# Layer 2's projections as plain fp32 matmuls, with no split of weights or activations

## The chip, the cores and the metric

The kernel runs on all 8 cores of one Trainium2 chip. Each core works on its own columns (frames) with its own copy of all weights, and no core talks to another. The metric is the device time of the slowest core in microseconds (us). The profile shows one execution of the program, on core 5, the slowest of its 8 cores (1266.6 to 1282.4 us).

## The reference

One inference step of a two-layer streaming encoder over a 528-frame prompt (16 learned frames and 512 given) and 64 frames of a running stream, all in fp32. Per layer:

```python
xn = rmsnorm(x, norm1_g)
q, k, v, sc_b, sc_c, sc_h, cf_a, cf_gate, gate_pre = jnp.split(xn @ w_in, IN_SPLITS, axis=-1)
y_attn = attend(rotary(q), rotary(k), v, sinks) @ w_attn_out        # sliding window, GQA
y_sc = (sc_b * causal_dwconv(sc_c * sc_h, sc_hist, w3)) @ w_sc_out   # width 3
glu = cf_a * sigmoid(cf_gate)
y_cf = silu(layernorm(causal_dwconv(glu, cf_hist, w31))) @ w_cf_out  # width 31
x = x + (g_attn * y_attn + g_sc * y_sc + g_cf * y_cf) @ w_o
h = causal_dwconv(rmsnorm(x, norm2_g) @ w_up, ffn_hist, w3)
hg, hu = jnp.split(h, 2, axis=-1)
x = x + (silu(hg) * hu) @ w_down
```

A final RMSNorm follows; the new keys, values and convolution states are outputs too. D_MODEL is 1024, D_FF 2816.

## The kernel before, in words

Channels lie on the 128 partitions, frames along the free dimension. All weights are cut into **panels** of 128 partitions by 8 tiles of 128 columns (512 KB each, 174 per layer, the d16 panels hold 6 useful tiles). One panel gives 128 output channels: TensorE loops over the 8 tiles k and adds into one PSUM bank; three banks are used in turn (`BANKS`). The order of all work is written out once, in `schedule()`, as a list of steps that every engine walks through in the same order; semaphores named by step hold the engines together, and each engine does its part strictly in that order.

The panels of a layer, in order: 16 for the GLU (`cg`, `ca`; sigmoid gate and value), `k`, `v`, 8 `q`; then attention `unit` steps (40 in layer 1, 16 in layer 2) with the 24 short-convolution panels (`sc`, `sh`, `sb`) between them; `ga`/`wa`, `gs`/`ws`, `gc`/`wc` (gate pre-activation and branch output, 16 panels each); 8 `wo`; then for three groups of 8, 8 and 6 hidden tiles the up-projection panels `ug`/`uu` and 8 down-projection panels (`d0`, `d8`, `d16`). Layer 1 works on up to 448 columns (258 in most panels), layer 2 on 78 in most panels (76 in the down-projections, 80 in `sc`/`sh`, 136 in the GLU, 256 in `k` and `v`).

**Split operands.** A matmul of type fp32r takes fewer passes than one of fp32, with fewer bits. To keep fp32 precision, weights and activations are split in two fp32r halves. For every panel ScalarE writes `w_hi` from `w_raw` (`weights_hi`, line 581), and VectorE (line 805) or, for every third panel of some kinds, GpSimd (line 428) writes `w_lo = w_raw - w_hi`, three or four panels ahead of TensorE (`following`, `AHEAD`). Four slots each hold raw, hi and lo panels (`RAWS`, `WS`), and the load of panel p waits for the lowering of panel p-4. Activations are split likewise: ScalarE writes the hi part, VectorE the lo part (lines 707 and 1004 after a norm, 1034 before `gs`, `gc`, `wo`, 586 and 819 for each FFN product). In layer 1 each tile takes three matmuls (lines 479 to 481: hi·hi, hi·lo, lo·hi). In layer 2 (`doubled`) it takes two: hi and lo columns of the activations are streamed as one moving operand of 2 x 128 (2 x 136 in the GLU) columns against `w_hi` (line 476) and against `w_lo` (line 477), and VectorE adds the two halves of the bank into `halves_sum` (line 845) before anything else reads the product. The 31-tap depthwise convolution is shared: VectorE does four channel tiles (line 813), spread over panel steps; GpSimd does the other four in one run (lines 417 to 424) that begins once the first four GLU tiles are there.

In each up-projection panel a last plain fp32 matmul with the identity adds two columns of state (line 485). Plain fp32 matmuls are also the column sums with a matrix of ones: of squares (line 497), of the convolution's output for the layernorm (line 504) and of its squares (line 511). The profile shows each plain fp32 matmul as two weight loads and two matmul records.

Of the kernel before, what the change touches and what calls it, by code (L numbers as in the profile page):

```python
# [19 lines left out]
F32 = mybir.dt.float32  # L20
# [45 lines left out]
RAWS, WS, AHEAD = 4, 4, 3  # L66
BANKS = 3
# [3 lines left out]
COMBS = 4  # L71
FULL_RATE = 256
# [106 lines left out]
def encoder(nc, at, weights, xt, vecs, consts, trig, masks, types, sinks, xmask, sel, kcache, vcache, ck, cv,  # L179
# [5 lines left out]

    S = Signals(nc, ctx, at)
# [5 lines left out]
    xn, branch = sb("xn_hi_lo", [128, KT, 2, XW[0]], F32R), sb("branch_hi_lo", [128, KT, 2, MAIN[0]], F32R)  # L192
# [3 lines left out]
    comb = sb("halves_sum", [128, COMBS, GLU_N[1]])  # L196

# [6 lines left out]
    raw = sb("w_raw", [128, RAWS, KT * 128])  # L204
    wh, wl = sb("w_hi", [128, WS, KT * 128], F32R), sb("w_lo", [128, WS, KT * 128], F32R)
# [54 lines left out]
    def operand(l, kind):  # L260

        if kind in ("cg", "ca"):
            n = GLU_N[l]
        elif kind in ("k", "v"):
            return xn, 0, KV_N[l], KT, (l, 1)
        elif kind in ("sc", "sh"):
            n = SC_N[l]
        elif kind in ("wa", "ws", "wc", "wo"):
            return branch, B0[l], MAIN[l], KT, (l, {"wa": "attn", "ws": "sc", "wc": "cf", "wo": "mix"}[kind])
        elif kind[0] == "d":  # L270
            return branch, B0[l] + S_H, MAIN[l] - S_H, dict(THIRDS)[int(kind[1:])], (l, kind)
# [41 lines left out]
    def doubled(l, kind):  # L313
        return l > 0 and kind not in ("k", "v")

    def emptied(p):

        l, kind, m = PANEL_LIST[p]
        return ("halves", p) if doubled(l, kind) else used(p)

    def product(l, kind, p, n):

        return (comb[:, p % COMBS, 0:n], ("halves", p)) if doubled(l, kind) else (PS[:, p % BANKS, 0:n], ("panel", p))

# [45 lines left out]
    def _(sp):  # L370
# [4 lines left out]
        for p in range(RAWS):  # L375
            sp.dma_start(raw[:, p, :], weights[p, :, :]).then_inc(*up(f"raw_in{p}", p, 16))
# [10 lines left out]
    def _(pool):  # L387
# [5 lines left out]
        for step, l, a, b, *p in STEPS:  # L393
# [60 lines left out]
    def _(pe):  # L454
        started = set()
        for step, l, a, b, *rest in STEPS:
            if step == "panel":
                p = rest[0]
                rhs, c0, n, nk, src = operand(l, a)
                both = doubled(l, a)  # L460
                w = max(n, FULL_RATE // 2) if both else n
                pe.wait_ge(*upto(*lowered(p)))
                if p >= BANKS:
                    pe.wait_ge(*upto(*emptied(p - BANKS)))
                out = PS[:, p % BANKS, 0:2 * w].rearrange("p (h n) -> p h n", h=2) if both else PS[:, p % BANKS, 0:n]
                for k in range(nk):
                    if src not in started and a == "wa":
                        pe.wait_ge(*upto("out_lo", (l, len(BLOCKS[l]) - 1, 1)))
                    elif src not in started:
                        pe.wait_ge(*upto("operand_lo", (src, k)))  # L470
                    ch = slice(128 * k, 128 * k + 128)
                    x = slice(c0 + n - w, c0 + n)
                    last = k == nk - 1 and a not in ("ug", "uu")
                    if both:
# [3 lines left out]
                    else:
                        T.matmul(out, wh[:, p % WS, ch], rhs[:, k, 0, x], start=k == 0, stop=False)  # L479
                        T.matmul(out, wh[:, p % WS, ch], rhs[:, k, 1, x], start=False, stop=False)  # L480
                        end = T.matmul(out, wl[:, p % WS, ch], rhs[:, k, 0, x], start=False, stop=last)  # L481
# [16 lines left out]
            elif step == "ln":  # L498
                n = CF_OUT[l]
                if a == 0:  # L500
                    pe.wait_ge(*upto("out_lo", (l, len(BLOCKS[l]) - 1, 1)))
# [18 lines left out]
            elif step == "unit":  # L520
# [39 lines left out]
                if n >= 0 and n % 4 == 3:  # L560
# [4 lines left out]
                    if blk or kv:  # L565
                        pe.wait_ge(*upto("out_lo", (l, blk - (kv == 0), 1 - kv)))
# [9 lines left out]
    def _(act):  # L576
        def weights_hi(p):
            act.wait_ge(*upto(f"raw_in{p % RAWS}", p))
            if p >= WS:
                act.wait_ge(*upto("panel", p - WS))  # L580
            A.activation(wh[:, p % WS, :], raw[:, p % RAWS, :], ACT.Copy).then_inc(*up("w_hi", p))  # L581
# [6 lines left out]
        def following(p):  # L588
            if p + AHEAD + 1 < DEPTH * PANELS:
# [3 lines left out]
        for step, l, a, b, *rest in STEPS:  # L593
            if step == "panel":
# [3 lines left out]
                n = operand(l, a)[2]  # L598
# [692 lines left out]
```

## Time and profile before

| what | value |
|---|---|
| median of 3 runs (lowest to highest) | 1283.78 us (1281.73 to 1333.58) |
| span of the profiled execution, core 5 | 1282.4 us |
| span of the eight cores in it | 1266.6 to 1282.4 us |
| mean granted TensorE clock, core 5 | 0.921 of 2.4 GHz |
| busy: TensorE, VectorE, ScalarE, GpSimd | 1098.0, 899.3, 632.8, 619.8 us |
| layer 1, layer 2 (from its first panel to the last column sum) | up to 746.8 us, 746.8 to 1270 us |

The profile page gives no time of its own for the profiled execution beyond the span; the median of the runs lies 1.4 us above it. How to read it: a busy share is an average over stages with different limits, so the table by stage is read first, then single rows. In a row of the timeline the second number is how long the record lasts; matmuls are pipelined and their records overlap, so the pace of a stream is the distance between two starts. A row "x12" merges 12 records; its length is from the first start to the last end.

### The profile page before, as it was taken

What the parts mean: (1) busy time and instruction counts of PE and PEld (TensorE: products, weight loads), DVE (VectorE), ACT (ScalarE), POOL (GpSimd) and SP (SyncE); (2) the same over time, 40 slices, a digit from 0 to 9 for tenths busy, and PEclk for the clock granted to TensorE, in tenths of its full rate; (3) what the DMA queues carried; (4) which work ended last, traced back from release to release, by engine and by line L of the source; (5) the groups of instructions that cost most, each with busy time, mean ns of one, the idle gap of its engine ahead of it and who ended that gap; (6) DMA issues with size and microseconds to landing.
All of it is one profiled execution on the core that took longest, in us unless ns stands there. A gap on an engine that the chain in (4) does not pass through costs nothing.

```text
span 1282.4 us, 21139 instructions; the slowest of 8 cores (1266.6 to 1282.4 us)
## 1 busy us (share of the span) xinstructions
PE 1098.0 (86%) x7712; PEld 992.8 (77%) x7712; DVE 899.3 (70%) x1722; ACT 632.8 (49%) x1231; POOL 619.8 (48%) x589
## 2 busy tenths in 40 slices
PE   4997899999979888999999679699987777878774
PEld 1997667768878887999999569577876776878774
DVE  3559646648984455766748979887896676878784
ACT  4434445554345544644535355466544654545452
POOL 1099999999600221222222516988894232232322
PEclk8899889989989898999999779899998788989897
DMA  8443322223563453545545427444467463566660
GB/s 230 123 157 116 99 67 83 83 66 115 139 176 107 146 165 116 156 157 167 177 157 175 149 67 252 142 146 135 149 212 191 130 215 132 183 196 197 199 197 27
DMA packets 52492, 189.02 MB, mean 147 GB/s; under 512 B 6358, under 2 KB 6673, under 8 KB 52388
## 3 DMA queue, kind: packets, MB, share of 16 engines
q1 hardware_dynamic: 51268, 185.45, 46.6%
q0 software_dynamic: 1120, 2.21, 0.6%
q8 instruction: 62, 1.02, 0.3%
q14 instruction: 42, 0.34, 0.1%
HBM read 186.70 MB, written 1.06 MB: 146 GB/s over the span
## 4 chain that ended last, share of the span: by engine, by line
PE 49%; DVE 22%; POOL 14%; issue 5%; ACT 5%; DMA 4%; SPq 0%; POOLq 0%; DVEq 0%; ACTq 0%
PE ps L479 12%; PE ps L480 11%; PE ps L481 11%; POOL tap_products L421 7%; POOL acc_short L424 6%; DVE w_lo L805 6%; PE ps L476 4%; PE ps L477 4%; DMA w_raw<-in_weights 2%; DVE acc_short L813 2%; DVE tmp L954 2%; PE ps L571 2%; ACT w_hi L581 2%; PE ps L547 1%; DMA frame_mask<-in_xmask 1%
## 5 line engine op out<-in xcount | busy, mean ns | idle before, releaser
L581 ACT ACTIVATE w_hi<-w_raw 128x1024 fp32r<-128x1024 f32 x348 | 364.8, 1053 | 206.1 <-PE ps L481 135.7
L428 POOL TENSOR_TENSOR w_lo<-w_raw,w_hi 128x1024 fp32r<-128x1024 f32 x67 | 168.2, 2510 | 544.6 <-ACT w_hi L581 544.6
L805 DVE TENSOR_TENSOR w_lo<-w_raw,w_hi 128x1024 fp32r<-128x1024 f32 x281 | 348.3, 1240 | 98.6 <-ACT w_hi L581 97.7
L479 PE MATMUL ps<-xn_hi_lo,w_hi 128*128 128x258 f32 (+4 forms) x960 | 287.4, 299 | 18.3 <-DVE xn_hi_lo L1004 15.7
L480 PE MATMUL ps<-xn_hi_lo,w_hi 128*128 128x258 f32 (+4 forms) x960 | 278.8, 290 | 0.0
L481 PE MATMUL ps<-xn_hi_lo,w_lo 128*128 128x258 f32 (+4 forms) x960 | 277.4, 289 | 0.0
L476 PE MATMUL ps<-xn_hi_lo,w_hi 128*128 128x256 f32 (+1 forms) x928 | 243.3, 299 | 25.1 <-DVE xn_hi_lo L1004 10.3
L421 POOL TENSOR_SCALAR tap_products<-glu,vec 128x258 f32<-128x258 f32 (+1 forms) x240 | 243.1, 1013 | 0.0
L477 PE MATMUL ps<-xn_hi_lo,w_lo 128*128 128x256 f32 (+1 forms) x928 | 234.3, 289 | 0.0
L476 PEld LDWEIGHTS ps<-xn_hi_lo,w_hi 128*128 128x128 f32 x928 | 182.2, 196 | 36.4 <-issue 19.0
L479 PEld LDWEIGHTS ps<-xn_hi_lo,w_hi 128*128 128x128 f32 x960 | 185.8, 194 | 30.8 <-issue 24.0
L424 POOL TENSOR_TENSOR acc_short<-acc_short,tap_products 128x258 f32<-128x258 f32 (+1 forms) x240 | 187.5, 781 | 36.2 <-POOL tap_products L421 1.2
L480 PEld LDWEIGHTS ps<-xn_hi_lo,w_hi 128*128 128x128 f32 x960 | 186.5, 194 | 0.3
L481 PEld LDWEIGHTS ps<-xn_hi_lo,w_lo 128*128 128x128 f32 x960 | 186.4, 194 | 0.3
L477 PEld LDWEIGHTS ps<-xn_hi_lo,w_lo 128*128 128x128 f32 x928 | 182.8, 197 | 0.0
L476 PE MATMUL ps<-branch_hi_lo,w_hi 128*128 128x256 f32 x432 | 120.3, 311 | 39.7 <-DVE branch_hi_lo L1034 18.4
L479 PE MATMUL ps<-branch_hi_lo,w_hi 128*128 128x258 f32 (+1 forms) x432 | 128.9, 298 | 24.0 <-DVE branch_hi_lo L1034 16.4
L480 PE MATMUL ps<-branch_hi_lo,w_hi 128*128 128x258 f32 (+1 forms) x432 | 126.4, 293 | 0.0
L481 PE MATMUL ps<-branch_hi_lo,w_lo 128*128 128x258 f32 (+1 forms) x432 | 125.7, 291 | 0.0
L476 PEld LDWEIGHTS ps<-branch_hi_lo,w_hi 128*128 128x128 f32 x432 | 91.2, 211 | 42.5 <-DVE branch_hi_lo L819 18.8
L477 PE MATMUL ps<-branch_hi_lo,w_lo 128*128 128x256 f32 x432 | 116.9, 302 | 0.0
L813 DVE SCALAR_TENSOR_TENSOR acc_short<-glu,vec,acc_short 128x258 f32<-128x258 f32 (+1 forms) x240 | 110.4, 505 | 0.0
(143 smaller groups left out, 1548.9 us busy)
## 6 DMA issues: line engine op xcount, KB each, us to landing
w_raw<-in_weights SPq DMA_DIRECT2D x348, 512.0 KB, 4.2
x_layer<-in_xt SPq DMA_DIRECT2D x4, 448.0 KB, 10.2
vec<-in_vecs SPq DMA_DIRECT2D x1, 808.0 KB, 17.3
cos_sin<-in_trig POOLq DMA_DIRECT2D x1, 448.0 KB, 10.4
cos_sin<-in_trig POOLq DMA_DIRECT2D x1, 392.0 KB, 3.6
out_y<-x_layer POOLq DMA_DIRECT2D x8, 39.0 KB, 1.8
out_cf_out<-glu POOLq DMA_DIRECT2D x2, 120.0 KB, 7.7
frame_mask<-in_xmask SPq DMA_DIRECT2D x1, 168.0 KB, 17.1
```

What stands on the lines that cost most here:

```text
L421: GP.tensor_scalar(part, src, w, None, ALU.mult).then_inc(*up("tap_part", (l, m, k)))
L424: GP.tensor_tensor(dst, dst, part, ALU.add).then_inc(*up("tap_late", (l, m, k)))
L428: GP.tensor_tensor(wl[:, q % WS, :], raw[:, q % RAWS, :], f(wh[:, q % WS, :]), ALU.subtract).then_inc(*up(*lowered(q)))
L476: T.matmul(out, wh[:, p % WS, ch], rhs[:, k, :, x], start=k == 0, stop=False)
L477: end = T.matmul(out, wl[:, p % WS, ch], rhs[:, k, :, x], start=False, stop=last)
L479: T.matmul(out, wh[:, p % WS, ch], rhs[:, k, 0, x], start=k == 0, stop=False)
L480: T.matmul(out, wh[:, p % WS, ch], rhs[:, k, 1, x], start=False, stop=False)
L481: end = T.matmul(out, wl[:, p % WS, ch], rhs[:, k, 0, x], start=False, stop=last)
L571: end = T.matmul(PS[r, B_OUT, :], vals[0:w, r], PT[0:w, j, :], start=j == 0, stop=j == len(tiles) - 1)
L581: A.activation(wh[:, p % WS, :], raw[:, p % RAWS, :], ACT.Copy).then_inc(*up("w_hi", p))
L805: V.tensor_tensor(wl[:, p % WS, :], raw[:, p % RAWS, :], f(wh[:, p % WS, :]), ALU.subtract).then_inc(*up("w_lo", p))
L813: inst = V.scalar_tensor_tensor(dst, src, col(l, "cfw", m * CF_K + k), dst, ALU.mult, ALU.add)
```

## The change

In layer 2 every projection becomes one plain fp32 matmul per tile, straight from the loaded panel and from unsplit activations. The stored weights and activations of layer 1 are untouched.

```diff
+SLOTS = RAWS + 2 * WS
-COMBS = 4
-FULL_RATE = 256
...
+def slot_of(p):
+
+    if p < PANELS:
+        return p % RAWS
+    first = [p0 % RAWS for p0 in range(PANELS - RAWS, PANELS)]
+    order = first + [at + s for s in first for at in (RAWS, RAWS + WS)]
+    return order[(p - PANELS) % SLOTS]
...
-    raw = sb("w_raw", [128, RAWS, KT * 128])
-    wh, wl = sb("w_hi", [128, WS, KT * 128], F32R), sb("w_lo", [128, WS, KT * 128], F32R)
+    wslot = sb("w_slots", [128, SLOTS, KT * 128])
+    raw = wslot[:, 0:RAWS, :]
...
+    def slot_free(p):
+
+        if p < PANELS:
+            return lowered(p - RAWS)
+        i = p - PANELS
+        if i < RAWS:
+            return lowered(PANELS - RAWS + i)
+        if i < SLOTS:
+            return "panel", PANELS - RAWS + (i - RAWS) // 2
+        return "panel", p - SLOTS
...
         for p in range(RAWS, DEPTH * PANELS):
-            sp.wait_ge(*upto(*lowered(p - RAWS)))
-            sp.dma_start(raw[:, p % RAWS, :], weights[p, :, :]).then_inc(*up(f"raw_in{p % RAWS}", p, 16))
+            i, w = slot_of(p), width(p)
+            sp.wait_ge(*upto(*slot_free(p)))
+            sp.dma_start(wslot[:, i, 0:w], weights[p, :, 0:w]).then_inc(*up(f"w_in{i}", p, 16))
...
+                    if l:
+
+                        if src not in started:
+                            pe.wait_ge(*upto(*whole_ready(a, k)))
+                        end = T.matmul(out, wslot[:, slot_of(p), ch], whole(a, k), start=k == 0, stop=last)
+                        continue
-                    if both:
-
-                        T.matmul(out, wh[:, p % WS, ch], rhs[:, k, :, x], start=k == 0, stop=False)
-                        end = T.matmul(out, wl[:, p % WS, ch], rhs[:, k, :, x], start=False, stop=last)
...
+                if l:
+                    for m in range(KT):
+                        V.scalar_tensor_tensor(xw[:, m, XW[l] - n:XW[l]], norm_src(l, a, m), col(l, g, m), rstd[:, 0:n], ALU.mult, ALU.mult).then_inc(*up("operand", ((l, a), m)))
+                    continue
...
-                    halves = PS[:, p % BANKS, 0:2 * w].rearrange("p (h n) -> p n h", h=2)
-                    V.tensor_reduce(ps, halves[:, w - n:w, :], AX.X, ALU.add).then_inc(*up("halves", p))
```

`slot_free` is the new condition for a load: a panel of layer 2 is loaded once TensorE has finished with the panel 12 places earlier. `width` cuts the loads and the lowering of the d16 panels from 1024 to 768 columns, in both layers. In layer 2 the lowering (581, 805, 428), the halves' sum (845), and every activation split (707, 1004, 586, 819, 774, 1034, 1025) go away; normalised tiles are written by one VectorE operation each, and FFN products, attention outputs and the layernorm's SiLU are written straight to where TensorE reads them.

TensorE, the last up-projection panel of layer 2 and the start of its d16 panels. Before:

```order
L485 MATMUL ps<-vec,con 128x2
L476 MATMUL ps<-xn_hi_lo,w_hi 128x256
L477 MATMUL ps<-xn_hi_lo,w_lo 128x256
...
L485 MATMUL ps<-vec,con 128x2
L476 MATMUL ps<-branch_hi_lo,w_hi 128x256
L477 MATMUL ps<-branch_hi_lo,w_lo 128x256
```

and now:

```order
L542 MATMUL ps<-vec,con 128x2
L530 MATMUL ps<-xn_whole,w_slots 128x78 x8
L542 MATMUL ps<-vec,con 128x2
L530 MATMUL ps<-branch_whole,w_slots 128x76 x12
L554 MATMUL ps<-squares,con 128x78
```

Sixteen fp32r matmuls of 256 columns per panel have become eight plain ones of 78.

VectorE, one pair of up-projection panels of layer 2 (946 and 948 are the two convolution taps, 954 the product). Before:

```order
L845 TENSOR_REDUCE halves_sum<-ps 128x78
L805 TENSOR_TENSOR w_lo<-w_raw,w_hi 128x1024
L946 SCALAR_TENSOR_TENSOR tmp<-halves_sum,vec,tmp 128x76
L948 SCALAR_TENSOR_TENSOR tmp<-halves_sum,vec,tmp 128x76
L845 TENSOR_REDUCE halves_sum<-ps 128x78
L946 SCALAR_TENSOR_TENSOR tmp<-halves_sum,vec,tmp 128x76
L948 SCALAR_TENSOR_TENSOR tmp<-halves_sum,vec,tmp 128x76
L954 TENSOR_TENSOR tmp<-tmp 128x76
L819 TENSOR_TENSOR branch_hi_lo<-tmp,branch_hi_lo 128x76
```

and now:

```order
L1007 SCALAR_TENSOR_TENSOR tmp<-ps,vec,tmp 128x76
L1009 SCALAR_TENSOR_TENSOR tmp<-ps,vec,tmp 128x76
L1007 SCALAR_TENSOR_TENSOR tmp<-ps,vec,tmp 128x76
L1009 SCALAR_TENSOR_TENSOR tmp<-ps,vec,tmp 128x76
L1015 TENSOR_TENSOR branch_whole<-tmp 128x76
```

The sums of halves, the lowering of weights and the split of the product are gone; the taps read PSUM directly.

## Rows read from the trace of the kernel before

**Rows 1.** The profile page, its first line: span and instructions.

```profile
span 1282.4 us, 21139 instructions; the slowest of 8 cores (1266.6 to 1282.4 us)
```

**Rows 2.** Stages of layer 2, by panels: cg, q, sc, ga, gs4, wc, ug, end.

```profile
core 5: us, PE busy (x) PEld busy (x) DVE busy (x) ACT busy (x) POOL busy (x), PEclk, DMA share, GB/s
747.00:793.00 46.00, 43.94 (x304) 41.64 (x305) 40.60 (x71) 23.95 (x32) 19.25 (x13) 0.88 0.56 178
793.00:822.50 29.50, 18.84 (x137) 16.64 (x136) 26.90 (x88) 13.50 (x23) 26.45 (x38) 0.89 0.57 188
822.50:914.40 91.90, 89.55 (x533) 67.69 (x532) 70.70 (x172) 54.99 (x115) 82.25 (x130) 0.96 0.41 133
914.40:975.20 60.80, 52.15 (x401) 49.63 (x401) 57.49 (x136) 30.59 (x46) 55.47 (x69) 0.97 0.66 199
975.20:1012.70 37.50, 23.54 (x163) 22.40 (x162) 18.31 (x44) 21.14 (x41) 5.07 (x5) 0.79 0.52 136
1012.70:1080.70 68.00, 51.77 (x385) 50.08 (x385) 50.59 (x99) 34.02 (x64) 19.52 (x8) 0.90 0.60 193
1080.70:1269.20 188.50, 153.58 (x1157) 150.29 (x1158) 147.03 (x284) 96.82 (x210) 53.87 (x23) 0.91 0.55 171
1269.20:1282.40 13.20, 0.75 (x6) 0.45 (x4) 3.21 (x12) 1.88 (x3) 4.31 (x8) 0.66 0.08 24
```

**Rows 3.** Timeline, TensorE: two records of a split panel at full clock (start, length).

```profile
976.24 0.28 PE L476 MATMUL ps<-xn_hi_lo,w_hi 128*128 128x256 f32 x1
976.36 0.28 PE L477 MATMUL ps<-xn_hi_lo,w_lo 128*128 128x256 f32 x1
```

**Rows 4.** Timeline, weight loads of plain fp32 matmuls: 106, 258 and 2 columns.

```profile
970.85 1.42 PEld L504 LDWEIGHTS ps<-acc_short,con 128*128 128x128 f32 x12
...
382.17 3.36 PEld L504 LDWEIGHTS ps<-acc_short,con 128*128 128x128 f32 x16
...
1240.02 0.31 PEld L485 LDWEIGHTS ps<-vec,con 128*128 128x128 f32 x2
```

**Rows 5.** Timeline, weight loads of a split panel at half clock.

```profile
994.13 0.33 PEld L476 LDWEIGHTS ps<-xn_hi_lo,w_hi 128*128 128x128 f32 x1
994.35 0.33 PEld L477 LDWEIGHTS ps<-xn_hi_lo,w_lo 128*128 128x128 f32 x1
...
994.99 0.33 PEld L476 LDWEIGHTS ps<-xn_hi_lo,w_hi 128*128 128x128 f32 x1
```

**Rows 6.** Windows around two falls of the clock; columns as in rows 2.

```profile
990.20:993.60 3.40, 3.36 (x13) 2.58 (x13) 0.00 (x0) 2.02 (x7) 0.00 (x0) 0.50 0.07 29
993.60:997.00 3.40, 3.40 (x18) 3.40 (x18) 0.00 (x0) 2.61 (x3) 0.00 (x0) 0.50 0.00 0
997.00:1000.40 3.40, 3.40 (x30) 3.40 (x30) 2.52 (x4) 2.33 (x3) 0.00 (x0) 1.00 0.12 24
...
1075.50:1082.30 6.80, 2.06 (x9) 1.94 (x10) 4.50 (x16) 4.48 (x10) 0.00 (x0) 0.75 0.24 77
```

**Rows 7.** Weight lowering, groups of 747 to 1270 us; then one lowering before layer 2.

```profile
L805 DVE TENSOR_TENSOR w_lo<-w_raw,w_hi 128x1024 fp32r<-128x1024 f32 x136 | 167.1, 1229 | 11.3 <-ACT w_hi L581 10.4
L428 POOL TENSOR_TENSOR w_lo<-w_raw,w_hi 128x1024 fp32r<-128x1024 f32 x35 | 85.1, 2431 | 247.4 <-ACT w_hi L581 247.4
...
726.46 2.77 DVE L805 TENSOR_TENSOR w_lo<-w_raw,w_hi 128x1024 fp32r<-128x1024 f32 x1
```

**Rows 8.** GpSimd's taps of layer 2, groups; then one tap beside no lowering.

```profile
L421 POOL TENSOR_SCALAR tap_products<-glu,vec 128x106 f32<-128x106 f32 x120 | 95.0, 791 | 0.0
L424 POOL TENSOR_TENSOR acc_short<-acc_short,tap_products 128x106 f32<-128x106 f32 x120 | 76.9, 641 | 18.1 <-POOL tap_products L421 0.6
...
899.26 0.55 POOL L421 TENSOR_SCALAR tap_products<-glu,vec 128x106 f32<-128x106 f32 x1
```

**Rows 9.** Timeline: the first attention unit of layer 2 on TensorE.

```profile
819.96 0.55 PE L545 MATMUL ps<-sinks 2*128 2x1 f32 x2 [8.50 <-DVE q_then_merged L893]
```

**Rows 10.** Windows at the start, DMA queues full; columns as in rows 2.

```profile
12.00:16.00 4.00, 4.00 (x6) 1.70 (x6) 0.00 (x0) 1.18 (x3) 0.00 (x0) 1.00 1.01 345
20.00:24.00 4.00, 0.00 (x0) 0.00 (x0) 2.89 (x3) 3.96 (x5) 0.00 (x0) 1.00 0.94 250
```

More of the change, by code:

```diff
@@ L184, in sb, with over @@
         return ctx.enter_context(nc.sbuf_tensor(name, shape, dt))
+    def over(start, name, shape, dt):
+        return nc.alloc_sbuf_tensor_at(name, shape, dt, offset=start)
     S = Signals(nc, ctx, at)
@@ L264, in operand @@
         elif kind in ("k", "v"):
-            return xn, 0, KV_N[l], KT, (l, 1)
+            return 0, KV_N[l], KT, (l, 1)
         elif kind in ("sc", "sh"):
@@ L306, in pool_lowers, with width, out_done @@
         l, kind, _ = PANEL_LIST[p]
-        return p > AHEAD and p % 3 == 2 and (kind in ("gc", "wc", "wo", "ug", "uu") or kind[0] == "d" or l > 0 and kind in ("cg", "ca"))
+        return l == 0 and p > AHEAD and p % 3 == 2 and (kind in ("gc", "wc", "wo", "ug", "uu") or kind[0] == "d")
     def lowered(p):
         return ("w_lo_pool" if pool_lowers(p) else "w_lo"), p
[L313 to L323, printed above, removed]
+    def width(p):
+        return 128 * tiles_in(PANEL_LIST[p][1])
+    def slot_free(p):
[7 more added lines that the diff above has]
+        return "panel", p - SLOTS
+    def out_done(l, blk, kv):
+        return ("out_hi" if l else "out_lo"), (l, blk, kv)
     def used(p):
@@ L458, in _ @@
                 p = rest[0]
[L459 to L462, printed above, removed]
+                c0, n, nk, src = operand(l, a)
+                if l == 0:
+                    pe.wait_ge(*upto(*lowered(p)))
+                else:
+                    pe.wait_ge(*upto(f"w_in{slot_of(p)}", p))
                 if p >= BANKS:
-                    pe.wait_ge(*upto(*emptied(p - BANKS)))
@@ L465, in _ @@
-                out = PS[:, p % BANKS, 0:2 * w].rearrange("p (h n) -> p h n", h=2) if both else PS[:, p % BANKS, 0:n]
+                    pe.wait_ge(*upto(*used(p - BANKS)))
+                out = PS[:, p % BANKS, 0:n]
+                rhs = branch if a in ("wa", "ws", "wc", "wo") or a[0] == "d" else xn
                 for k in range(nk):
+                    ch = slice(128 * k, 128 * k + 128)
+                    x = slice(c0, c0 + n)
+                    last = k == nk - 1 and a not in ("ug", "uu")
+                    if l:
[3 more added lines that the diff above has]
+                        continue
@@ L467, in _ @@
                     if src not in started and a == "wa":
-                        pe.wait_ge(*upto("out_lo", (l, len(BLOCKS[l]) - 1, 1)))
+                        pe.wait_ge(*upto(*out_done(l, len(BLOCKS[l]) - 1, 1)))
                     elif src not in started:
                         pe.wait_ge(*upto("operand_lo", (src, k)))
-                    ch = slice(128 * k, 128 * k + 128)
-                    x = slice(c0 + n - w, c0 + n)
-                    last = k == nk - 1 and a not in ("ug", "uu")
@@ L474, in _ @@
-                    if both:
-                        T.matmul(out, wh[:, p % WS, ch], rhs[:, k, :, x], start=k == 0, stop=False)
-                        end = T.matmul(out, wl[:, p % WS, ch], rhs[:, k, :, x], start=False, stop=last)
[L478 to L481, printed above, removed]
+                    T.matmul(out, wh[:, p % WS, ch], rhs[:, k, 0, x], start=k == 0, stop=False)
@@ L482, in _ @@
+                    T.matmul(out, wh[:, p % WS, ch], rhs[:, k, 1, x], start=False, stop=False)
+                    end = T.matmul(out, wl[:, p % WS, ch], rhs[:, k, 0, x], start=False, stop=last)
                 if a in ("ug", "uu"):
                     m = b + FT * (a == "uu")
-                    end = T.matmul(PS[:, p % BANKS, w - 66:w - 64], ident, col(l, "ffg", m * S_H, S_H), start=False, stop=True)
+                    end = T.matmul(PS[:, p % BANKS, n - 66:n - 64], ident, col(l, "ffg", m * S_H, S_H), start=False, stop=True)
@@ L588, in following @@
         def following(p):
-            if p + AHEAD + 1 < DEPTH * PANELS:
+            if p + AHEAD + 1 < PANELS:
                 weights_hi(p + AHEAD + 1)
@@ L597, in _ @@
                     product_hi(*late.pop())
-                n = operand(l, a)[2]
-                ps, there = product(l, a, p, n)
+                n = operand(l, a)[1]
+                ps, there = PS[:, p % BANKS, 0:n], ("panel", p)
                 free = used(p)
@@ L670, in _ @@
                         A.activation(g, g, ACT.Silu).then_inc(*up("ff_silu", (l, b)))
-                        late.append((l, b))
+                        if l == 0:
+                            late.append((l, b))
                 if a not in ("sh", "ug", "uu"):
@@ L821, in following @@
         def following(p):
-            if p + AHEAD < DEPTH * PANELS and not pool_lowers(p + AHEAD):
+            if p + AHEAD < PANELS and not pool_lowers(p + AHEAD):
                 weights_lo(p + AHEAD)
@@ L1016, in _ @@
                 n = a - LAG - 1
-                if n >= 0 and n % 4 == 3:
+                if l == 0 and n >= 0 and n % 4 == 3:
                     blk, u = divmod(n, UNITS)
@@ L1025, in _ @@
                     V.tensor_tensor(bl[r, :, c], src, f(bh[r, :, c]), ALU.subtract).then_inc(*up("out_lo", (l, blk, kv)))
-            elif step == "split":
+            elif step == "split" and l == 0:
                 for m in range(KT):
```

98 lines of the change are left out of this document (67 added, 31 removed).

## The prediction, made before the result was known

> **What bounds the kernel now.** I read the span first [rows 1], then the table by stage [rows 2], then the pace of single records. Layer 1 (to 747 us) is touched only at its end, so the question is the 535 us after it. In rows 2 no engine bounds layer 2 throughout. TensorE's column is full only in the attention stage (89.55 of 91.90 us). In the q stage it is busy for 18.84 of 29.50 us and waits 8.50 us at one go for VectorE's rotary work [rows 9]. In the ga/wa stage VectorE is full (57.49 of 60.80). In the FFN both lie near 80% (153.58 and 147.03 of 188.50), because they take turns: VectorE lowers weights, adds halves, and so releases the next panel late. The lowering alone holds VectorE 167.1 us and GpSimd 85.1 us [rows 7]. The last thing to read is the column PEclk: the granted TensorE clock is 0.79 to 0.97 by stage. It has two levels, 1.00 (2.4 GHz) and 0.50 (1.2 GHz), and falls where TensorE stands still; I come back to this, since my forecast hangs on it.
>
> **TensorE's new pace.** Split records start 0.12 us apart [rows 3], more exactly 0.118, so a panel (16 records) takes 1.89 us. A plain fp32 matmul is two passes. With 106 columns twelve passes have their loads 0.112 us apart ((1.42 - 0.19)/11), with 258 columns 0.211 us ((3.36 - 0.19)/15), with 2 columns about 0.12 us [rows 4]. So below some 136 columns the weight load sets the pace, and streaming 78 columns (0.211/258 us each) fills only 0.064 of each 0.112 us. A panel then takes 16 x 0.112 = 1.79 us: the change takes only 0.1 us, 5%, from TensorE's own work; k and v (256 columns) grow from 2.86 to 3.4 us each. All other gain must come from waits. At half clock loads are 0.215 us apart ((994.99 - 994.13)/4) [rows 5], 0.213 over many, and a panel takes 16 x 0.213 = 3.41 us, split or plain.
>
> **What the removed work is worth.** With lowering, halves and splits gone, VectorE and ScalarE have slack everywhere but in the q stage, and TensorE's stream is the bound. The last lowerings of layer 1's end (2.77 us [rows 7] and one of 1.2), the narrower d16 lowering, and one operation per normalised tile instead of three bring the first panel of layer 2 from 746.8 to about 740.3. GpSimd's taps start some 20 us earlier and lose their slow neighbour: a product takes 0.55 us alone against 0.79 on average [rows 8]; 172 us of taps become about 120, and end before TensorE needs them. Loads: 12 slots hold some 21 us of work, so the four-slot loop of load, hi, lo is gone. At the start, with the queues full, a core got 250 to 345 GB/s [rows 10], 299 on average over 20 us, or 1.75 us per 512 KB panel; TensorE asks for one per 1.79 us at best. I cost loads at nothing: the slots and every pause of TensorE cover them; without that cover, at 250 GB/s, they would take 2.1 us a panel, 0.3 us more on some 110 panels, 33 us.
>
> **The clock.** At 990.2 to 993.6 TensorE's records are busy 3.36 of 3.40 us with plain fp32 passes of 106 columns, and the clock stays at 0.50; it is back at 1.00 after the next 3.4 us, filled by split records of 256 columns, which at half clock stream without a pause (256/1.2 GHz = 0.213 us, their whole distance) [rows 6]. Every return of the clock in layer 2 comes behind such a stream (or behind 136- or 272-column and 512-column attention work). After the change most panels offer nothing like it: at half clock 78 columns x 2 passes stream 0.130 of every 0.213 us, thinner than the 106-column row. So I take it that once the clock has fallen it stays down through 78-column panels. It falls where TensorE waits, and the change leaves the waits that have no cover: the layernorm's chain of squares (line 511) and the norm before the FFN, where TensorE was busy 2.06 of 6.80 us and the clock fell [rows 6]. The Trainium skill says otherwise, TensorE: Matmul & The Clock Gate, Part 1: the throttled state is the default, and keeping the engine busy releases it; the plain stream has no gaps, so by that rule the clock would come back each time. It would make the sum below 1148 instead of 1330.
>
> **The sum**, stage by stage against rows 2, full clock / my forecast:
> - start: 740.3 / 740.3.
> - GLU, k, v (before 46): first panel paced by 8 norm tiles 5.0, 15 x 1.83, 6.8 for k and v, 3 at half clock: 42 / 42. (136 columns stream without a pause, so here the clock returns.)
> - q (29.5): VectorE bound, some 2.1 us a panel: 21 / 21.
> - attention (91.9): 24 x 0.1 us and a few stalls off: 84 / 104. The wait before it lets the clock fall, and until the first 512-column products, 8 panels (1.63 us each more) and 6 units (1 us each more) run at half clock.
> - ga, wa, first gs, ws (60.8): 24 x 1.79 + 1.8: 44.6 / 44.6.
> - layernorm to gc (37.5): 9 panels and the squares: 23 / 30 (4 panels before the squares at full clock, 5 behind them at half).
> - wc, wo (68): 23 panels; 47 / 23 x 3.41 + 3 (squares) + 4 (norm) = 85.5.
> - FFN (188.5): 44 panels of 18 passes and 176 down-projection matmuls; at full clock 88.3 + 39.3 + 5 = 132 / at half 44 x 18 x 0.213 + 352 x 0.213 + 3 = 247.5.
> - end (13.2): 13 / 13.
>
> Sums: 1147 and 1328. The median of the runs shown lies 1.4 us above the profiled span, so 1148 and 1330. The gains of the middle stages (some 30 us) are given back by 59 us in the FFN and 17 in wc/wo.
>
> **Rivals.**
> 1. The clock returns in the plain stream, as the cited rule has it: 1148, faster by 10.6%. For it: nowhere in this trace does a long gapless stream as thin as 78 columns run at half clock, so the 106-column stretch, whose passes come in pairs that wait for ScalarE, is the nearest row, not the same case. Against it: that stretch is busy by its records. Chance 0.25, with loads as the next limit (up to 1180).
> 2. The clock falls only at the norm before the FFN, or comes back in parts: panels from gs6 to wo stay at full clock, 28 x 1.63 + 1.6 = 47 us less: 1283, no change. For it: the pairs of squares may follow each other fast enough at full clock. Against: in rows 2 that stage has 0.79. Chance 0.12.
> 3. The attention and ga/wa stages stay at half clock as well: 24 x 1.63 = 39 us more: 1369, and up to 1410. The clock must fall once behind the last 512-column product, for which one stalled panel may do. Chance 0.13.
> 4. That the change does not do what it says I exclude: the order of instructions shows eight plain matmuls per panel and no lowering in layer 2.
>
> **The numbers.** My forecast (half clock from the squares to the end) has 0.50, at 1330, its own range 1290 to 1350: the bounds are the attention stage (84 to 110) and the five panels around the squares. The two sides: slower from the point at which more than half of the FFN runs at half clock together with wc/wo; faster if neither does. A measurement of this kernel can tell about 2%, 26 us. Faster by over 2% (under 1258): rival 1 and a little of 2, 0.27. Within 2%: most of rival 2 and the low end of the forecast, 0.15. Slower: 0.58. The range 1143 to 1368 leaves out the far side of rivals 1 and 3, under 0.2 together.
>
> **What would show it.** Right: PEclk at or near 0.50 from the squares to the end, load distances of 0.213 us in ug/uu, an FFN of 240 to 250 us with VectorE under half busy, and TensorE waiting for almost nothing. The q wait down from 8.5 to about 4 us. GpSimd's taps done before TensorE reaches the layernorm's column sum (line 504 before). Wrong: PEclk near 1.00 in the FFN, with 0.112 us between loads (rival 1); or waits of TensorE on panel loads of more than a few us in all, which my zero for the loads excludes; or passes of 78 columns at full clock clearly longer than 0.112 us.

## The result

The changed kernel takes 1325.82 us (median of 4 runs, 1325.48 to 1326.6), the kernel before 1282.76 us (4 runs): a ratio of 1.0351, 95% interval 1.0331 to 1.037. It is 3.5% slower. The forecast was 1330 us. (In some runs the cores of one die were granted a lower clock than the others: medians here are of all runs, ratios leave such runs out, and where too few remained no ratio is given.) The page of its profiled execution (1326.6 us, core 5) begins so:

```profile
span 1324.3 us, 20105 instructions; the slowest of 8 cores (1312.2 to 1324.5 us)
PE 1226.9 (93%) x7696; PEld 1129.2 (85%) x7696; DVE 612.4 (46%) x1338; ACT 442.3 (33%) x995; POOL 465.9 (35%) x553
PEclk8898879999898998999998895699955555555555
```

VectorE lost 287 us of work against before (612.4 for 899.3) and ScalarE 190, and the kernel is longer. The last row is the granted clock in 40 slices: the last eleven, and all of the FFN, are at 5, that is at 1.2 GHz. By stage (columns: length, busy us and records of TensorE, its weight loads, VectorE, ScalarE, GpSimd, then granted clock, DMA share, GB/s), with the stages as in [rows 2] (GLU with k and v; q; attention; ga to gs3; gs4 to gc7 split at wc; FFN; end):

```profile
739.00:778.70 39.70, 39.70 (x288) 38.68 (x289) 9.11 (x38) 2.66 (x9) 18.23 (x37) 0.93 0.73 226
778.70:798.50 19.80, 17.14 (x136) 15.51 (x134) 15.10 (x69) 4.59 (x14) 17.19 (x36) 0.94 0.73 240
798.50:905.60 107.10, 107.10 (x532) 79.88 (x531) 35.44 (x124) 33.21 (x91) 84.59 (x176) 0.76 0.36 114
905.60:950.40 44.80, 44.80 (x402) 44.79 (x402) 17.66 (x75) 5.49 (x14) 0.00 (x0) 1.00 0.96 278
950.40:980.00 29.60, 28.15 (x163) 27.34 (x161) 5.36 (x24) 14.31 (x34) 0.00 (x0) 0.66 0.49 173
980.00:1064.90 84.90, 82.39 (x385) 82.00 (x385) 8.99 (x37) 6.40 (x18) 0.00 (x0) 0.50 0.45 149
1064.90:1312.50 247.60, 247.29 (x1158) 247.08 (x1158) 40.20 (x149) 23.90 (x119) 0.54 (x1) 0.50 0.36 115
1312.50:1324.30 11.80, 0.71 (x2) 0.50 (x2) 2.41 (x9) 1.72 (x3) 4.31 (x8) 0.50 0.09 27
```

Read the FFN's row first: TensorE's records fill 247.29 of 247.60 us, VectorE works 40.20 us, and the clock is 0.50 throughout. TensorE waits for nobody, and its own records fill the stage. The ga to gs3 row holds the same kind of panels at 1.00: there 24 panels take 44.80 us, 1.87 each with the column sum between them. All that TensorE waited for from the first panel of layer 2 on, the 4.4 us wait ahead of that panel included:

```profile
PE ps L530 <- DVE xn_whole L1054: 6.4, 2, 4.4
PE ps L602 <- DVE q_then_merged L954: 2.7, 1, 2.7
PE ps L568 <- ACT squares L848: 1.4, 2, 1.2
PE ps L554 <- ACT squares L749: 0.9, 2, 0.5
```

11.4 us in all, none of it for a load of weights. Where the clock fell, on TensorE (start, length, wait before):

```profile
955.70 1.95 PE L530 MATMUL ps<-acc_short,w_slots 128*128 128x78 f32 x16
958.85 0.66 PE L568 MATMUL ps<-squares,con 128*128 128x106 f32 x4 [1.20 <-ACT squares L848]
959.74 3.43 PE L568 MATMUL ps<-squares,con 128*128 128x106 f32 x12 [0.22 <-ACT squares L848]
962.96 3.57 PE L530 MATMUL ps<-xn_whole,w_slots 128*128 128x78 f32 x16
966.33 3.62 PE L530 MATMUL ps<-acc_short,w_slots 128*128 128x78 f32 x16
```

The panel at 955.70 takes 1.95 us, the one at 966.33 takes 3.62. Between them lie a wait of 1.20 us and one of 0.22. The two are panels of the same kind and differ only in the clock. From 959.9 us it is 0.50 to the end of the program, 364 us, with hardly a gap in TensorE's records up to 1312 us. The other stretch at 0.50 begins behind the q wait (2.7 us) and lies in the attention stage:

```profile
959.90:1324.30 364.40, 350.48 (x1636) 349.13 (x1636) 54.57 (x205) 44.42 (x167) 4.85 (x9) 0.50 0.37 121
796.10:850.70 54.60, 54.60 (x184) 39.86 (x184) 13.90 (x46) 11.70 (x32) 47.34 (x100) 0.50 0.24 81
```

| stage | before | forecast | after | padded (below) |
|---|---|---|---|---|
| first panel of layer 2 at | 746.8 | 740.3 | 738.9 | 734.9 |
| GLU, k, v | 46.0 | 42 | 39.8 | 39.8 |
| q | 29.5 | 21 | 19.8 | 19.9 |
| attention | 91.9 | 104 | 107.1 | 85.6 |
| ga to gs3 | 60.8 | 44.6 | 44.8 | 44.7 |
| gs4 to gc | 37.5 | 30 | 29.6 | 26.6 |
| wc, wo | 68.0 | 85.5 | 84.9 | 48.5 |
| FFN | 188.5 | 247.5 | 247.6 | 132.6 |
| end | 13.2 | 13 | 11.8 | 11.7 |

### The profile page after: what moved, and what is told of

It reads as the page before. It is cut to its first block, busy times and chain, and to the rows that moved or that the text cites. A ratio compares the mean times of both kernels' runs of the same rounds, so it can differ in the third digit from the quotient of the medians.

```text
span 1324.3 us, 20105 instructions; the slowest of 8 cores (1312.2 to 1324.5 us)
## 1 busy us (share of the span) xinstructions
PE 1226.9 (93%) x7696; PEld 1129.2 (85%) x7696; DVE 612.4 (46%) x1338; ACT 442.3 (33%) x995; POOL 465.9 (35%) x553
## 4 chain that ended last, share of the span: by engine, by line
PE 81%; DVE 11%; ACT 2%; DMA 2%; issue 2%; SPq 0%; POOL 0%; ACTq 0%; DVEq 0%; POOLq 0%
PE ps L530 36%; PE ps L536 11%; PE ps L537 11%; PE ps L538 10%; PE ps L628 3%; DVE acc_short L884 3%; PE ps L604 3%; DVE w_lo L876 2%; PE ps L614 2%; PE ps L542 1%; DMA frame_mask<-in_xmask 1%; PE ps L602 1%; PE ps L554 1%; PE ps L603 1%; DMA w_slots<-in_weights 1%
## 5 line engine op out<-in xcount | busy, mean ns | idle before, releaser
L530 PE MATMUL ps<-xn_whole,w_slots 128*128 128x78 f32 (+3 forms) x1888 | 338.3, 357 | 6.4 <-DVE xn_whole L1054 6.4
L530 PEld LDWEIGHTS ps<-xn_whole,w_slots 128*128 128x128 f32 x1888 | 327.4, 267 | 14.3 <-issue 13.2
L536 PE MATMUL ps<-xn_hi_lo,w_hi 128*128 128x258 f32 (+3 forms) x944 | 283.2, 300 | 20.0 <-DVE xn_hi_lo L1071 17.8
L537 PE MATMUL ps<-xn_hi_lo,w_hi 128*128 128x258 f32 (+3 forms) x944 | 274.2, 291 | 0.0
L538 PE MATMUL ps<-xn_hi_lo,w_lo 128*128 128x258 f32 (+3 forms) x944 | 274.1, 290 | 0.0
L639 ACT ACTIVATE w_hi<-w_slots 128x1024 fp32r<-128x1024 f32 (+1 forms) x174 | 182.2, 1048 | 148.1 <-PE ps L538 132.9
L876 DVE TENSOR_TENSOR w_lo<-w_slots,w_hi 128x1024 fp32r<-128x1024 f32 (+1 forms) x143 | 175.3, 1226 | 86.2 <-ACT w_hi L639 85.9
L536 PEld LDWEIGHTS ps<-xn_hi_lo,w_hi 128*128 128x128 f32 x944 | 183.2, 194 | 31.7 <-issue 25.4
L537 PEld LDWEIGHTS ps<-xn_hi_lo,w_hi 128*128 128x128 f32 x944 | 183.8, 195 | 0.3
L538 PEld LDWEIGHTS ps<-xn_hi_lo,w_lo 128*128 128x128 f32 x944 | 183.0, 194 | 0.2
L530 PE MATMUL ps<-branch_whole,w_slots 128*128 128x76 f32 (+1 forms) x608 | 121.7, 390 | 0.0
L530 PEld LDWEIGHTS ps<-branch_whole,w_slots 128*128 128x128 f32 x608 | 119.4, 303 | 0.0
L536 PEld LDWEIGHTS ps<-branch_hi_lo,w_hi 128*128 128x128 f32 x432 | 85.7, 198 | 24.2 <-issue 11.7
```

The source lines that it names most:

```text
L530: end = T.matmul(out, wslot[:, slot_of(p), ch], whole(a, k), start=k == 0, stop=last)
L639: A.activation(wh[:, p % WS, 0:w], raw[:, p % RAWS, 0:w], ACT.Copy).then_inc(*up("w_hi", p))
L876: V.tensor_tensor(wl[:, p % WS, 0:w], raw[:, p % RAWS, 0:w], f(wh[:, p % WS, 0:w]), ALU.subtract).then_inc(*up("w_lo", p))
```

## Experiments: what holds the clock down

Four kernels were run on one chip, on which the kernel before took 1290.25 us (7 runs); ratios are to that. The changed kernel was not run there, but the second of the four, which adds only a thin filler to it, comes to nearly its ratio (1.0354 for 1.0351).

**A wide burst ahead of the FFN.** Eight plain matmuls of 512 columns, whose results nobody reads, stand ahead of the first up-projection panel, where TensorE waits for the norm:

```diff
                 out = PS[:, p % BANKS, 0:n]
+                if (l, a, b) == (1, 'ug', 0):
+                    for _ in range(8):
+                        T.matmul(PS[:, p % BANKS, 0:512], ident, vec[:, 0:512], start=True, stop=True)
```

> The changed kernel with 8 extra plain fp32 matmuls of 512 columns (results thrown away) on TensorE ahead of the first up-projection panel of layer 2, in the wait for the norm. Theory (the thin 78-column stream holds a full clock but does not bring it back): the granted clock goes from 0.50 to 1.00 right behind them and the FFN stage shrinks from 247.6 us towards 132; about 1325.8 - 115.6 + 5 = 1215 us if nothing lets it fall again, up to 1270 if a wait at the d panels does. Rival A (a plain fp32 stream of 78 columns is run at half clock whatever came before, or the level is set by something outside TensorE's recent work): FFN stays at 247 us, total 1330. Rival B (the FFN would be bound by panel loads as soon as the clock is back): clock 1.00, but TensorE waits for loads and the stage lies above 150 us.

Measured: 1222.36 us, ratio 0.9475 (0.9439 to 0.9512). The burst on TensorE, the first panels behind it, and then the windows before, during and after it:

```profile
1072.39 8.43 PE L523 MATMUL ps<-vec,con 128*128 128x512 f32 x16
1080.65 1.91 PE L533 MATMUL ps<-xn_whole,w_slots 128*128 128x78 f32 x16
```

```profile
1071.50:1075.00 3.50, 3.12 (x5) 1.60 (x6) 1.49 (x6) 1.88 (x3) 0.00 (x0) 0.50 0.48 150
1075.00:1080.70 5.70, 5.70 (x15) 2.56 (x14) 0.95 (x5) 0.00 (x0) 0.00 (x0) 0.99 0.01 3
1080.70:1210.30 129.60, 129.30 (x1157) 129.14 (x1155) 38.41 (x140) 23.69 (x118) 0.55 (x1) 1.00 0.68 220
```

The FFN's 1157 records are those of the changed kernel (1158), column for column, and take 129.60 us instead of 247. The clock rose inside the burst and stayed up through 129.6 us of the thin stream, a wait of 0.3 us included. So here the thin stream keeps whichever level it finds. That 0.3 us, for a product of VectorE at a down-projection, is the only wait of the stage: neither loads nor VectorE become the bound at twice the pace.

**A thin burst in the same place**, 16 matmuls of 78 columns:

```diff
+                    for _ in range(16):
+                        T.matmul(PS[:, p % BANKS, 0:78], ident, vec[:, 0:78], start=True, stop=True)
```

> The same place, but 16 extra matmuls of 78 columns, which last as long at half clock (16 x 0.427 = 6.8 us). Theory (it is columns streamed and not the lack of gaps that brings the clock back): still 0.50 to the end, about 1325.8 + 5 = 1331 us. Rival (TensorE only has to be kept from standing still before the FFN): as the wide burst, 1215 to 1270 us.

Measured: 1334.94 us (2 runs), ratio 1.0354 (1.0303 to 1.0406). The filler and the panel behind it:

```profile
1063.79 7.04 PE L523 MATMUL ps<-vec,con 128*128 128x78 f32 x32
1070.62 3.62 PE L533 MATMUL ps<-xn_whole,w_slots 128*128 128x78 f32 x16
```

The FFN behind it:

```profile
1070.60:1318.00 247.40, 247.26 (x1160) 247.05 (x1159) 38.88 (x142) 23.62 (x118) 0.55 (x1) 0.50 0.35 115
```

7 us of records without a gap, but the panel still takes 3.62 us, and the clock stays 0.50. So it was not enough to fill the wait: with the same operands in the same place, 512 columns per matmul brought the clock back and 78 did not.

**Padding.** Instead of a burst, the matmuls themselves stream 128 columns. The extra ones are old data to the left (for `wo` to the right) of the operand; readers take their columns from behind them in the bank. First in the FFN alone, then in every panel of layer 2 that has fewer than 128:

```diff
+    def pads(l, kind):
+        n = operand(l, kind)[1]
+        if l == 0 or n >= 128 or not (kind in KINDS or kind[0] == "d" and "d" in KINDS):
+            return 0, 0
+        return (0, 128 - n) if kind == "wo" else (128 - n, 0)
...
-        return xw[:, k, c0:c0 + n]
+        return xw[:, k, c0 - e:c0 + n]
...
-                out = PS[:, p % BANKS, 0:n]
+                out = PS[:, p % BANKS, 0:e + n + f_]
```

> The changed kernel with every up- and down-projection matmul of layer 2 streaming 128 columns instead of 78 or 76 (the extra columns are old data, their products are read by nobody; GpSimd sets 1 tile of padding once). Theory: the clock returns within the first panels of the FFN, and at full clock 128 columns (0.107 us) still fit under the 0.112 us between loads, so the FFN takes 132 to 140 us: total 1210 to 1222 us. Rival A (clock set otherwise): at half clock 128 columns take 0.213 us, so 1326 us, no change. Rival B (more columns are just more work): slower than 1326 us.

Measured: 1218.82 us, ratio 0.9452 (0.9407 to 0.9497). The first 7 us of the FFN and the rest:

```profile
1070.40:1077.50 7.10, 7.10 (x46) 7.10 (x47) 2.40 (x11) 1.32 (x5) 0.00 (x0) 0.71 0.23 73
1077.50:1204.00 126.50, 125.24 (x1117) 124.74 (x1115) 37.78 (x139) 23.39 (x116) 0.54 (x1) 1.00 0.71 222
```

The clock is back 4 us into the stage.

> The same padding to 128 columns in every panel of layer 2 that has fewer (q, sc, sh, sb, ga to wc, wo and the FFN). Theory: PEclk near 1.00 in all stages but for a few us behind each wait; attention stage 84 to 90 us, squares to wc 23, wc and wo 47, FFN 132: total 1148 to 1165 us. If the attention stage stays at 107 us though its clock is up, its 3 us over the forecast are not the clock's. Rival: as for the FFN alone, 1326 us or more.

Measured: 1160.11 us, ratio 0.9004 (0.897 to 0.9039). Run once more on another chip, with more rounds:

> The padded kernel again, unchanged, for comparison on the same chip and in more rounds: ratio to before 0.897 to 0.904 as the first time.

Measured: 1146.38 us (5 runs), before 1280.06 us on the same chip, ratio 0.8959 (0.8936 to 0.8982), just below the 0.897 expected. Its stages, core 6 (columns as above):

```profile
794.60:880.20 85.60, 85.60 (x533) 64.31 (x532) 35.78 (x124) 33.24 (x91) 73.88 (x155) 0.97 0.48 145
880.20:924.90 44.70, 44.70 (x401) 44.70 (x401) 18.21 (x75) 5.45 (x14) 11.32 (x22) 1.00 0.90 239
924.90:951.50 26.60, 20.59 (x162) 19.63 (x160) 5.12 (x23) 14.27 (x35) 0.00 (x0) 0.89 0.80 271
951.50:1000.00 48.50, 45.45 (x385) 45.21 (x385) 9.28 (x38) 6.20 (x18) 0.00 (x0) 0.95 0.77 250
1000.00:1132.60 132.60, 131.63 (x1159) 131.28 (x1160) 40.17 (x149) 24.05 (x120) 0.54 (x1) 0.99 0.67 215
```

The ga to gs3 stage, whose clock was up anyway, takes 44.7 us with 128 columns and 44.8 with 78: at full clock the padding costs nothing that shows. The stages that had run at half clock shrink: attention by 21.5 us, gs4 to gc by 3.0, wc and wo by 36.4, the FFN by 115. With about 64% more columns streamed in the padded panels (128 for 78) the program is some 13% shorter than the changed kernel (the two ratios, 0.8959/1.0351 = 0.866; the kernels ran on different chips).

## Experiments: what lets it fall

**Filling one wait.** The changed kernel, with three wide matmuls in the 1.2 us wait ahead of the squares:

```diff
                         if m == 0:
+                            if l:
+                                nxt = PANELS + PANEL_LIST[PANELS:].index((1, "gs", 6))
+                                pe.wait_ge(*upto(*used(nxt - BANKS)))
+                                for _ in range(3):
+                                    T.matmul(PS[:, nxt % BANKS, 0:512], ident, vec[:, 0:512], start=True, stop=True)
                             pe.wait_ge(*upto("ln_mean", l))
```

> The changed kernel (78 columns) with 3 plain matmuls of 512 columns, results thrown away, in TensorE's 1.2 us wait ahead of the layernorm's squares. Theory (it is that wait in a thin stream which lets the clock fall, and nothing else takes it down until the norm before the FFN): clock 1.00 from the squares to the last wo panel, about 8 + 25.6 + 16 = 50 us less, 1276 us, FFN still 247 us. Rival (the 0.2 us pauses between the pairs of squares let it fall anyway): 1326 us.

Measured: 1326.64 us (2 runs), ratio 1.0239 (1.0097 to 1.0382), an interval too wide to tell it from the changed kernel's. The windows of core 4 say what happened: from the squares, from gs6, a pause, wc and wo, the FFN.

```profile
957.00:970.40 13.40, 12.74 (x93) 10.79 (x92) 2.40 (x12) 3.32 (x12) 0.00 (x0) 1.00 0.73 242
970.40:979.30 8.90, 8.90 (x82) 8.88 (x80) 2.73 (x11) 6.42 (x13) 0.00 (x0) 1.00 0.55 149
979.30:983.80 4.50, 0.13 (x2) 0.00 (x0) 0.00 (x0) 4.47 (x12) 0.00 (x0) 0.86 0.80 289
983.80:1068.80 85.00, 82.46 (x384) 82.09 (x385) 9.22 (x38) 6.21 (x18) 0.00 (x0) 0.50 0.45 143
```

The theory (1276 us) missed. Its rival has the time (1326 us) but not the reason. The clock did survive the squares, the 0.2 us pauses between their pairs included. But the five panels behind them, now twice as fast, caught up with ScalarE, and TensorE stood for 4.4 us ahead of the first wc panel. There the clock fell, and wc to wo and the FFN took 85.0 and 248.2 us, for 84.9 and 247.6 in the changed kernel. At half clock this wait does not exist (it is in no row of the changed kernel): the slow stream covered it. A stream that cannot bring its clock back loses it, until wide work comes, at the first wait that lets it fall.

**What the 4.4 us wait is for.** The same stretch on ScalarE:

```profile
975.74 1.28 ACT L866 ACT_TABLE_LOAD   x1 [2.43 <-DVE acc_short L1121]
977.03 5.07 ACT L866 ACTIVATE branch_whole<-acc_short,vec 128x10 f32<-128x10 f32 x16
982.12 1.28 ACT L679 ACT_TABLE_LOAD   x1
983.41 0.54 ACT L679 ACTIVATE gate<-ps,vec 128x78 f32<-128x78 f32 x2
```

TensorE starts the first wc panel at 983.84. The SiLU operations (line 866) begin at 977.03, so the first tile is ready long before. What came just ahead is the gate of gs7 (line 679), queued behind sixteen SiLU operations and a table load; it frees the bank, three panels back, that wc writes. The padded kernel has the same wait, put down to "issue".

**Filling three waits of the padded kernel** (3 wide matmuls ahead of the squares, 9 ahead of the first wc panel into bank 7, 5 ahead of the first ug panel):

```diff
+                if (l, a, b) == (1, "wc", 0):
+                    pe.wait_ge(*upto("ln_var", l))
+                    for _ in range(9):
+                        T.matmul(PS[:, B_OUT, :], ident, vec[:, 0:512], start=True, stop=True)
```

> The padded kernel with such extra matmuls in three waits: 3 ahead of the squares, 9 ahead of the first wc panel (which waits 4.4 us for ScalarE), 5 in the norm's wait before the FFN. Theory: the three short falls of the clock there go (3.4 us at half speed ahead of gs6, 6.8 at wc, 3.4 at ug), worth 5 to 8 us: 1152 to 1155 us, ratio 0.893 to 0.897. Rival (the extra matmuls overrun the waits, or the falls come one place later): 1157 to 1165 us.

Measured: median 1167.7 us, lowest 1150.19 (5 runs; no ratio). Core 0:

```profile
797.00:1131.00 334.00, 332.13 (x2649) 301.69 (x2647) 107.21 (x404) 81.92 (x272) 81.99 (x169) 1.00 0.67 213
...
944.81 7.89 PE L538 MATMUL ps<-vec,con 128*128 128x512 f32 x18
952.53 1.95 PE L557 MATMUL ps<-branch_whole,w_slots 128*128 128x128 f32 x16
```

The clock is 1.00 for 334 us, and nothing is gained: nine of these matmuls (18 passes) last 7.7 us, and the wait was 4.4. The six cores whose mean clock is 0.95 or more span 1138.5 to 1143.3 us, the eight of the padded kernel, on another chip, 1138.5 to 1144.3. The rival named the reason, since the nine fillers overran their wait by 3.3 us; its time (1157 to 1165 us) is not shown, as the two chips differ.

**Closing the wait instead of filling it.** The padded kernel, with the layernorm's last step moved behind gs7, so that its gate goes first, and with one and two wide matmuls in the other two waits:

```diff
-            if kind == "ws" and m in LN_AFTER:
+            if kind == "ws" and m in LN_AFTER[:2 + (l == 0)]:
                 steps.append(("ln", l, LN_AFTER.index(m), None))
+            if l and (kind, m) == ("gs", KT - 1):
+                steps.append(("ln", l, 2, None))
```

> The padded kernel with the layernorm's last step (scaling and SiLU) one panel later in layer 2, behind gs7, so that ScalarE's gate of gs7 is not queued behind 16 SiLU operations; 1 matmul of 512 columns to fill the wait ahead of the squares and 2 in the norm's wait before the FFN. Theory (TensorE's 4.4 us wait at the first wc panel is for the bank that this gate frees): the wait falls below 0.5 us, wc starts 3 to 4 us earlier, no fall of the clock at wc; with the two fills 5 to 8 us less than the padded kernel run beside it. Rival (the wait is for the SiLU'd tiles themselves): it stays, and only the fills' 2 to 3 us show.

Measured: 1142.08 us (4 runs), ratio 0.8921 (0.8901 to 0.8941), 4.3 us less than the padded kernel beside it, where 5 to 8 were expected (from the start of gs4 to the end of the last panel it is 7.8 us less, 198.8 for 206.7, but the core compared starts layer 2 3.2 us later). This is the fastest version, 10.8% faster than before. On core 0:

```profile
947.11 1.95 PE L555 MATMUL ps<-xn_whole,w_slots 128*128 128x128 f32 x16
948.89 3.88 PE L555 MATMUL ps<-branch_whole,w_slots 128*128 128x128 f32 x16
952.61 1.95 PE L555 MATMUL ps<-xn_whole,w_slots 128*128 128x128 f32 x16
```

```profile
802.00:1128.00 326.00, 322.26 (x2623) 296.89 (x2621) 107.55 (x404) 82.30 (x274) 82.49 (x170) 1.00 0.71 218
```

The 4.4 us wait is gone once the gate goes first, so it was for the bank. The rival has a share: this panel takes 3.7 us instead of 1.8, since its tiles leave the SiLU one per 0.63 us. From the squares' end to wc it is 9.0 us instead of 14.3, and the clock is 1.00 from 802 us to the last panel.

## Experiments: where the gain at full clock comes from

**No lowering, the split matmuls as before.** In layer 2 of the kernel before, `w_hi` and `w_lo` are not written; layer 2 multiplies what layer 1 left in them, so its results are wrong and only its time counts. The load of a panel waits for TensorE's panel four places earlier, where it had waited for the lowering:

```diff
-            if p + AHEAD + 1 < DEPTH * PANELS:
+            if p + AHEAD + 1 < PANELS:
                 weights_hi(p + AHEAD + 1)
...
-                pe.wait_ge(*upto(*lowered(p)))
+                pe.wait_ge(*upto(*lowered(p) if p < PANELS else (f"raw_in{p % RAWS}", p)))
```

> The kernel before with only the weight lowering of layer 2 left out (no hi or lo panel is written there, so layer 2 multiplies stale halves; loads wait for TensorE's panel four places earlier; split matmuls, sums of halves, activation splits and four slots stay). Theory (the lowering's turns of VectorE were the cost, the matmul form next to nothing): all of layer 2 runs at TensorE's split pace of 1.89 us a panel with its clock up, FFN 44 x 2.12 + 41.5 + 5 = 140 us, total some 10 to 30 us above the padded kernel's 1160, a ratio to before of 0.905 to 0.93. Rival (the gain needs the direct reads of PSUM, the unsplit activations or the 12 slots): above 1230 us, ratio over 0.955.

Measured: 1204.72 us (5 runs, the lowest 1190.53), ratio 0.9232 (0.9119 to 0.9345). The FFN, and the two largest sums of TensorE's waits in layer 2 behind its first panel:

```profile
1033.00:1180.00 147.00, 141.45 (x1160) 139.86 (x1160) 66.94 (x244) 35.42 (x148) 0.55 (x1) 0.98 0.75 230
```

```profile
PE ps L476 <- DMA w_raw<-in_weights: 8.0, 5, 4.9
PE ps L545 <- DVE q_then_merged L893: 6.1, 1, 6.1
```

About three quarters of what the padded kernel gains (0.077 of 0.104 in ratio; by the interval, 0.066 to 0.088, and on another chip) come from not lowering the weights, with the split matmuls still in place. With their 256 columns the clock is 0.98. The FFN is 147 us against a TensorE sum of 140. So most of the cost was the lowering (on VectorE, ScalarE and GpSimd together, with the loads that waited for it; the run does not part them), and the ratio lies within the 0.905 to 0.93 expected. The time lies above the 1170 to 1190 us that the expectation comes to, but so did before, with 1297.64 us on this chip.

**Four slots instead of twelve** in the padded kernel:

```diff
-    return order[(p - PANELS) % SLOTS]
+    return order[(p - PANELS) % 4]
```

> The kernel padded to 128 columns with a ring of 4 slots in layer 2 instead of 12. Theory (loads cost nothing, since TensorE asks for a panel per 1.79 us and a load lands in about 4): 0 to 10 us over the padded kernel, ratio 0.90 to 0.91. Rival (the 12 slots carry part of the gain, since the queue needs several loads in flight): over 20 us more, ratio over 0.918, with TensorE waiting for loads in every stage.

Measured: 1161.98 us, ratio 0.8962 (0.8876 to 0.9047) on a chip where the padded kernel itself was not run; the ratio is too wide to tell the two apart, so the stages must. The largest difference is in ga to gs3 (core 4):

```profile
881.20:935.70 54.50, 48.70 (x402) 48.02 (x402) 18.31 (x75) 5.46 (x14) 12.11 (x24) 0.94 0.79 228
```

```profile
PE ps L550 <- DMA w_slots<-in_weights: 5.7, 2, 4.8
```

54.5 us instead of 44.7, with 5.7 us of waiting for loads, one of 4.8, and the clock down in its wake. The padded kernel has no wait for loads in layer 2 on the cores read. With four slots core 4 waits 8.3 us for them there and core 1 14.0 us in 16 waits, 8.1 of it in this stage and the rest in short waits (1.0 us at most) in the GLU, wc to wo and the FFN. The ring is worth some 10 us in ga to gs3 and a few more elsewhere. That is the upper end of the theory (0 to 10 us); the rival's over 20 us did not come, though its waits in other stages did, in small.

## Why the prediction was right, and where it missed

1. **TensorE's pace.** Forecast 0.112 us between loads at full clock and 0.213 at half. After: 16 loads in 1.79 us (930.62 to 932.41) and a `wo` panel in 3.42 us, 0.214 each. It held, and with it the sums of the stages that are nothing but panels: 44.8 for 44.6, 84.9 for 85.5, 247.6 for 247.5 us. (The FFN's terms as written, 44 x 18 x 0.213 + 352 x 0.213 + 3, add up to 246.7.)
2. **What the removed work is worth.** Held: first panel at 738.9 for 740.3, GLU to v 39.8 for 42, q 19.8 for 21. GpSimd's product takes 0.556 us (median of 120) for the forecast 0.55, its taps take 117.8 us in all (67.9 and 49.9) for 120 and end at 893.6, 12 us ahead of the ga stage. The q wait is 2.7 us, not 4. The kernel without lowering shows the cause by itself.
3. **Loads at nothing.** Held for twelve slots, at half clock and at full. The forecast gave the credit to slots and pauses together; four slots cost some 10 us in the stage whose panels follow each other without a pause, so there it is the ring that earns it.
4. **The clock.** The fall at the squares and the level after it were as forecast, and the burst, the padding and the thin filler show the mechanism rather than argue it. The Trainium skill's TensorE: Matmul & The Clock Gate, Part 1, would have had the clock return to an engine that is kept busy. The trace disagrees for this stream: the FFN's records fill 247.29 of 247.60 us, and the clock is 0.50; likewise the thin filler's 7 us. It agrees for a wide one, in the burst.
5. **The mis-sized term: attention.** Forecast 84 at full clock and 104 in all, measured 85.6 (padded) and 107.1. The half-clock stretch lasted 54.6 us, from 796.1 to 850.7, and cost 21.5 us for the forecast 20; the rest is 1.6 us in the base. It ended where the forecast had it end, in the first run of 512-column products (845.8 to 850.9); the single 384-column ones between the panels had not ended it. Four smaller terms came out below (start 1.4, GLU 2.2, q 1.2, end 1.2 us). The whole is 1324.3 for 1328, so part of that closeness is luck: errors of 3.3 us up and 6.0 us down cancel in part.
6. **The rivals' sums.** Rival 1, the kernel with its clock back, was priced at 1148; the padded kernel is that case, and takes 1146.4 (on a chip where before takes 1280.06; as a ratio 0.8959, for 0.894). Within it one step failed: gs4 to gc was 23 us at full clock and measured 26.6. The sum left out the 4.4 us wait for the gate behind the SiLU. In the forecast itself the same omission cost nothing only because the slow stream hides that wait, and that is luck. The trace of before has a wait there too: the panel ahead ends at about 1005 us, and the first wc panel starts at 1012.7, behind ScalarE's SiLU (1004.5 to 1007.5), the gate (1008.8) and the split (1011.8). The forecast took all of it to go with the split; the SiLU and the gate behind it stay. Rival 2, in which the stages to wo stay at full clock, could not come about by a fuller squares stage alone: the fall would have come at wc.

## What to carry to other kernels

Removing 287 us of VectorE work and replacing wide matmuls by thin ones are two changes. The first, with the columns kept at 128, was worth 10% here (0.8959), most of it from the lowering (0.9232 without it alone). The second took 15% back (1.0351 against 0.8959), because a stream of 78 columns could hold TensorE's clock but not win it back. When a change makes TensorE's moving operands narrower, look at what brought the clock back after each wait before, and compare the two levels of the new stream over one wait. Where weight loads set the pace, as they did here up to 128 columns, padding is free and was the simplest cure. Filler matmuls work too, but have to be shorter than the wait, and a faster stream uncovers waits that the slow one hid.

## What the runs showed of the hardware that was not expected

- The same 1158 records of TensorE take 247.6 us or 129.6 us, and the only difference is 8.4 us of wide work ahead of them. The lower level lasts 364 us, the full one at least the 129.6 us of the FFN.
- A plain fp32 matmul of 512 columns takes 0.86 us at full clock (18 passes in 7.7 us), so fillers are coarse: one covers most of a 1.2 us wait.
- Padding from 78 to 128 columns costs nothing measurable at full clock: 24 panels take 44.7 us with it and 44.8 without.
- Not shown: from which width on a stream brings the clock back, as none between 78 and 128 was tried. Nor was a kernel tried that closes every long wait without any wide work.
